# Gate logits and the last 192 columns of z in one product of the input projection

### Which function is being tuned?

```python
h = rmsnorm(x, norm_mix[l])
u = h @ w_in[l]                     # columns: q, k, v, z (512 each), b, a (4 each), conformer (1024)
y_dn = gated_deltanet(u[..., :o_z], u[..., o_z:o_b], u[..., o_b:o_a], u[..., o_a:o_c], ...)
#                     q, k, v       z                b               a
# gated_deltanet: beta = sigmoid(b), g = -exp(a_log) * softplus(a + dt_bias),
#                 chunked delta rule over q, k, v, beta, g -> o,
#                 o = rmsnorm(o) * o_norm * silu(z)
y_cf = conformer_conv(u[..., o_c:], ...)
x = x + concat([y_dn, y_cf]) @ w_out[l]
x = x + hier_moe(rmsnorm(x), ...)   # top-1 of 4 groups, then top-2 of its 8 experts
```

### Which lines change?

The 8 gate-logit columns lie right behind z in the weights. The product `ba` now takes the last 192 columns of z with them, 200 columns for each tile of tokens, and `z0` and `z1` keep the first 320. The first piece of the weights that is loaded grows by those 192 columns and the z piece shrinks by them. In `take`, ScalarE copies the bank of `ba` with two instructions, one for the z columns of both tiles and one for the logits, and the wait that guards the buffer of z moves there from `z0`.

```diff
+Z_TAIL = 192
+Z_HEAD = DN - Z_TAIL
+BA_TAIL = Z_TAIL + 2 * H
...
-    PIECES = [(4 * DN, DN_COLS)] + [(n * DN, (n + 1) * DN) for n in range(4)]
+    PIECES = [(4 * DN - Z_TAIL, DN_COLS)] + [(n * DN, (n + 1) * DN) for n in range(3)] + [(3 * DN, 4 * DN - Z_TAIL)]
...
+    z_tail = sem("p1_z_tail")
...
             for j in range(2):
                 for k in range(KD):
-                    ins = eng.matmul(dst[:, j * 8:j * 8 + 8], hT[:, k, j * P:(j + 1) * P],
-                                     w_sb[:, k, 4 * DN:DN_COLS], start=(k == 0), stop=(k == KD - 1))
+                    ins = eng.matmul(dst[:, j * BA_TAIL:(j + 1) * BA_TAIL], hT[:, k, j * P:(j + 1) * P],
+                                     w_sb[:, k, 4 * DN - Z_TAIL:DN_COLS], start=(k == 0), stop=(k == KD - 1))
...
-                        ins = eng.matmul(dst[:, :], hT[:, k, j * P:(j + 1) * P], w_sb[:, k, 3 * DN:4 * DN],
-                                         start=(k == 0), stop=(k == KD - 1))
+                        ins = eng.matmul(dst[:, 0:Z_HEAD], hT[:, k, j * P:(j + 1) * P],
+                                         w_sb[:, k, 3 * DN:3 * DN + Z_HEAD], start=(k == 0), stop=(k == KD - 1))
...
             if name == "ba":
-                eng.activation(ba[:, :, :], src[:, 0:16].rearrange("p (j c) -> p j c", j=2), ACT.Copy).then_inc(bank_taken, 1)
+                tails = src[:, 0:2 * BA_TAIL].rearrange("p (j c) -> p j c", j=2)
+                if it.chain:
+                    y_rows.after(eng, it.g * 2 - 1)
+                eng.activation(ZS[nxt][:, :, Z_HEAD:], tails[:, :, 0:Z_TAIL], ACT.Copy).then_inc(z_tail, 1)
+                eng.activation(ba[:, :, :], tails[:, :, Z_TAIL:], ACT.Copy).then_inc(bank_taken, 1)
...
                 j = int(name[1])
-                if it.chain and j == 0:
-                    y_rows.after(eng, it.g * 2 - 1)
-                eng.activation(ZS[nxt][:, j, :], src[:, :], ACT.Copy).then_inc(bank_taken, 1)
+                eng.activation(ZS[nxt][:, j, 0:Z_HEAD], src[:, 0:Z_HEAD], ACT.Copy).then_inc(bank_taken, 1)
```

### Where does the old version spend its time?

How to read it: one execution, slowest core, us unless ns; L and a number is a source line. 1 busy time by engine, 2 the same in 40 slices (tenths; PEclk the granted TensorE clock), 3 DMA queues, 4 the chain that set the end, 5 groups by cost and what they waited for, 6 DMA issues and landing times.

```text
span 2800.7 us, 32132 instructions
## 1 busy us (share of the span) xinstructions
PE 2576.9 (92%) x10966; PEld 1734.4 (62%) x10967; DVE 1311.5 (47%) x2713; ACT 687.5 (25%) x1203; POOL 416.7 (15%) x409
## 2 busy tenths in 40 slices
PE   7999999999999988999998807999999999999998
PEld 6789888888989787666664503444444444444443
DVE  3465564656566577998999231212222212122112
ACT  1232313122231323222222201222222222222222
POOL 0111211111121110000000051111121111111111
PEclk9999999999999999999999758999999999999999
DMA  4000000000000402111111274777757567779993
GB/s 170 16 1 24 23 1 24 1 24 1 24 23 1 143 1 71 68 68 68 68 53 53 83 210 172 267 258 270 270 190 260 196 254 270 267 263 337 349 344 132
DMA packets 90203, 372.17 MB, mean 133 GB/s; under 512 B 13040, under 2 KB 25328, under 8 KB 65520
## 3 DMA queue, kind: packets, MB, share of 16 engines
q1 hardware_dynamic: 60688, 273.14, 27.4%
q0 software_dynamic: 29408, 97.62, 9.4%
HBM read 299.39 MB, written 71.34 MB: 132 GB/s over the span
## 4 chain that ended last, share of the span: by engine, by line
PE 64%; DMA 15%; DVE 8%; issue 7%; POOL 2%; ACT 2%; SPq 0%; POOLq 0%; DVEq 0%; ACTq 0%
PE bank L390 10%; PE bank L1774 7%; PE bank L1755 7%; PE bank L1759 6%; PE bank L1171 6%; PE bank L1136 5%; PE bank L403 4%; DVE conv_out L1327 4%; DMA expert_w<-in_w_down 4%; DMA expert_w<-in_w_gate 4%; DMA expert_w<-in_w_up 3%; DMA out<-normed_sums,entries_now 3%; PE bank L488 2%; PE bank L508 2%; PE bank L512 2%
## 5 line engine op out<-in xcount | busy, mean ns | idle before, releaser
L390 PE MATMUL bank<-hT,mixer_weights 128*128 128x256 f32 x1536 | 379.5, 395 | 0.0
L1755 PE MATMUL bank<-expert_w,gathered_T 128*128 128x512 f32 x736 | 334.9, 609 | 33.7 <-DMA expert_w<-in_w_down 32.7
L1774 PE MATMUL bank<-expert_w,hidden_T 128*128 128x512 f32 x736 | 328.2, 599 | 12.6 <-DVE hidden_T L1849 12.6
L1759 PE MATMUL bank<-expert_w,gathered_T 128*128 128x512 f32 x736 | 323.4, 592 | 0.0
L390 PEld LDWEIGHTS bank<-hT,mixer_weights 128*128 128x128 f32 x1536 | 289.5, 197 | 34.7
L1755 PEld LDWEIGHTS bank<-expert_w,gathered_T 128*128 128x128 f32 x736 | 141.8, 195 | 221.8 <-issue 221.8
L1759 PEld LDWEIGHTS bank<-expert_w,gathered_T 128*128 128x128 f32 x736 | 139.8, 190 | 176.0 <-issue 176.0
L1774 PEld LDWEIGHTS bank<-expert_w,hidden_T 128*128 128x128 f32 x736 | 136.0, 190 | 175.4 <-issue 154.0
L1858 DVE SCALAR_TENSOR_TENSOR sum_rows<-bank,entries_now,residual_rows 128x512 f32<-128x512 f32 x92 | 66.7, 748 | 289.5 <-DMA residual_rows<-x_rows,entries_now 190.7
L1136 PE MATMUL bank<-hT,mixer_weights 128*128 128x256 f32 x896 | 196.0, 380 | 0.7 <-ACT hT L1224 0.7
L1327 DVE SCALAR_TENSOR_TENSOR conv_out<-glu,dw_taps,conv_out 128x256 f32<-128x256 f32 x480 | 192.6, 479 | 0.0
(11 more groups left out here) (276 smaller groups left out, 3395.5 us busy)
## 6 DMA issues: line engine op xcount, KB each, us to landing
expert_w<-in_w_gate SPq DMA_DIRECT2D x64, 1024.0 KB, 7.7
expert_w<-in_w_up SPq DMA_DIRECT2D x64, 1024.0 KB, 7.4
expert_w<-in_w_down SPq DMA_DIRECT2D x64, 1024.0 KB, 7.7
x_group<-in_x SPq DMA_DIRECT2D x16, 1024.0 KB, 5.8
mixer_weights<-in_w_in SPq DMA_DIRECT2D x4, 2048.0 KB, 15.9
residual<-in_x SPq DMA_DIRECT2D x8, 1024.0 KB, 8.9
x_rows<-x_mixed SPq DMA_DIRECT2D x8, 1024.0 KB, 5.1
h_rows<-h_ffn SPq DMA_DIRECT2D x8, 1024.0 KB, 6.8
```

The lines of the kernel that those rows point to most:

```text
L390: ins = eng.matmul(dst[:, (q // 2) * G_TOK:(q // 2 + 1) * G_TOK], w_sb[:, k, c * P:(c + 1) * P], hT[:, k, :], start=(k == 0), stop=(k == K ...
L1755: ins = eng.matmul(bG[:, :], xT[:, k, :], wg[half][:, k, :], start=(k == 0), stop=(k == KD - 1))
L1759: ins = eng.matmul(bU[:, :], xT[:, k, :], wu[half][:, k, :], start=(k == 0), stop=(k == KD - 1))
L1774: ins = eng.matmul(bY[n][:, :], haT[:, q, :], wd[half][:, q, n * HALF:(n + 1) * HALF], start=(q == 0), stop=(q == KE - 1))
```

### What were the times without the change?

| | before |
|---|---|
| median of three runs | 2802.07 us |
| profiled execution, span | 2800.7 us |
| TensorE busy | 2576.9 us (92%) |
| VectorE busy | 1311.5 us (47%) |
| ScalarE busy | 687.5 us (25%) |
| L378, gate logits, 8 columns, x256 | 40.5 us |
| L390, q, k and v, 256 columns, x1536 | 379.5 us |
| L403, z, 512 columns, x256 | 121.9 us |

### What happened to the run time?

Change in run time: -1.1%.

The changed kernel takes 2762.67 us, the median of four runs (2761.16 to 2768.01), against 2801.64 us for the kernel before in the same rounds: a ratio of 0.9886, with a 95% interval of 0.9858 to 0.9914. The profiled execution has a span of 2760.7 us, against 2800.7 us before.

What follows compares the result with a forecast made beforehand. TensorE was taken to bound the first pass: 4.4 plus 1.8 less 1.3 us, about 5 us in each of seven groups, 35 us, and about 4 us in the prologue, made 39 us: 2763 us, between 2747 and 2785.

Steps and rivals of the forecast that it cites:

- Columns are cheap in a narrow product: Gate product and z on TensorE, per group: 18.9 us before, 14.5 us with 192 z columns joined, 4.4 us less.
- The clock behind the gate product: First q fill behind the gate logits: 200-column records hold the clock that 8-column records lower, 1.8 us more saved per group.
- Waits: Shortened z fills bring waits at the group's end, where ScalarE has 0.81 us to spare after Silu: 1.3 us off.
- The sum: About 5 us saved in each of seven groups, 35 us, and about 4 us in the prologue: 39 us.
- The strongest way to a slower kernel: Wide gate product at the lower clock costs 11 us, not 4.7, and second-tile waits open: 2826 us; slower given 0.03.

### Why the time came out as predicted, and where the steps did not

The main cause is the narrow product. In each group, 32 records of 8 gate columns took 4.6 us of a TensorE that is busy nearly all the time, and with them the clock fell from 2.4 to 1.2 GHz, so that the first q fill behind them (eight records of 256 columns) took 3.5 us in place of 1.7. Given 192 columns of z, the records take 5.5 us and the clock holds, and z is 5.2 us shorter. With the joining alone undone, the same z columns computed beside the gate columns in a product of their own, the kernel took 2825.7 us, slower than the 2808.51 us of the kernel before in those rounds, where the change in its own rounds is 1.1% faster.

The steps of the prediction, for one group:

- **Columns are cheap in a narrow product, 4.4 us: the size right, the reason only in part.** The gate product was to go from 4.68 to 5.6 us and went to 5.49; z was to go from 14.2 to 8.9 us and went from 8 fills of 1.78 us to 8 of 1.13, 9.0 us. But the 4.68 us were not all the price of records: at the full clock the 8-column records start 0.112 us apart, which is 3.6 us for 32, and the other 1.1 us are the lower clock, which fell while they ran. The prediction counted that loss behind the product only. With 120 columns of z in place of 192 in the joint product, 128 columns in all, 32 records took 3.65 us, also 0.112 us apart, and the seven groups took 3.5 us less than in the change, so the gain does not go by the number of columns moved. The Trainium skill, "TensorE: Matmul & The Clock Gate", section "LDWEIGHTS (loading the stationary operand)", says that the time to load the stationary operand goes by its columns, 107 ns for 128 by its formula. At the full clock the trace comes near it: every record here has a load of its own, and 112 ns lie between two records of 8 columns as between two of 128. At the lower clock the 8-column records start 213 ns apart, twice the formula's time.
- **The clock behind the gate product, 1.8 us: right.** The q fill went from 3.55 to 1.72 us. The row that the prediction compared it with, from the group without gate logits, was a Conformer product of the same shape and not the q fill itself; the estimate held all the same. With the gate product widened and z left whole, so that TensorE has more columns than before, the kernel still took 2790.71 us against 2808.51; the granted clock over gate product and q fill in group 2 was 1.00 there, and in the kernel before it fell from 1.00 to 0.52 within the gate product and was 0.50 in the fill. The same page of the Trainium skill, section "What's actually happening", states two levels of this clock, 1.2 and 2.4 GHz, and says that the array is throttled unless it is active. The levels agree: eight records of 256 columns take 3.55 us at one and 1.72 us at the other. But here the clock fell with TensorE busy in every part of the gate product, on work that moves few columns.
- **Waits, 1.3 us off: the size about right, the reason only in part.** From the first z fill to the next group TensorE saved 4.15 us of the 5.2 us of z, so 1.05 us came back. The z fills of 1.1 us do cover the links of the serial inverse between which they stand, as forecast. The prediction put the rest on the length of Silu, which ScalarE runs before it copies v_new, a late result of the tile. With Silu cut from 2.76 to 1.06 us the stretch shrank by 0.43 us only. At six of the seven group starts behind it TensorE waits 0.36 to 0.70 us in the change, where the kernel before shows no wait, and still 0.24 to 0.58 us with Silu cut; its first product there needs the squares of q and k, and at three of the six the profile names them as what it waited for. By the rows, what is left of the wait is the table load and the squares that follow v_new on ScalarE, 2.3 us. (At the seventh, ahead of group 3, the kernel before waited too: 1.94 us, and 3.21 after, with no releaser shown.) In the kernel before, the same cut changed nothing (858.60 against 858.98 us for the seven groups), so it is the shorter fills that uncovered this chain.
- **The step that failed: the clock was followed only behind the gate product.** From the start of a group to the gate product it took 11.15 us in place of 10.26, means over seven groups. In group 2 the granted clock of that stretch was 0.73 after and 0.84 before. So 0.9 us went at a place that the prediction put at nothing; whether the change brings this about is not shown, as single groups took 9.0 to 12.4 us there before and 9.1 to 13.6 us after. Against that stand 0.5 us that the rest of the first tile gained (47.71 against 48.21 us): before, the lower clock lasted beyond the q fill.
- **The sum.** Per group that is 4.71 us (858.98 less 825.99, over seven) where about 5 were forecast, and 3.71 us in the prologue, which projects the first group with no chain beside it, where about 4 were forecast: 36.7 us, less 0.7 in the last group, which projects nothing ahead, 36.0 us at the end of the first pass. The forecast was 39. That the time fell on 2763 us all the same took another 4.0 us from the later passes, which run the same code; between kernels they differed by up to 14 us (1735.5 to 1749.9), so that part is luck: nothing shows it to be the change's.

The strongest way to a slower kernel, a clock that stays low through the wide product, did not come: the gate product took between 5.48 and 5.51 us in all seven groups.

### What carries over to other kernels?

At the same clock a float32 record of 8 columns cost here what one of 128 did, 0.112 us, so such records are the place for columns that another product of the same stationary operand would move; look for such neighbours in the weights. Read the row behind a run of narrow products as well: if the same work takes twice as long there as elsewhere and the granted clock is lower, the narrow work may have cost clock too. Here widening it paid even with 192 columns computed twice, 2790.71 us against 2808.51. And a filler between the links of a serial chain that gets shorter can uncover the other engines' chains; look for the place where they have the least time to spare.

### What was not expected of the hardware?

The start of a group, up to the gate product, ran slower in every kernel with a shortened z (means of 11.15 us in the change, 11.71 with gate columns and z columns in two products, 11.20 with 120 columns of z in the joint product and 10.71 with Silu cut short) than in every kernel with a whole one (10.26 us before, 10.03 with the gate product widened alone, 10.24 before with Silu cut short). The clock makes the difference between groups: in the change the two groups with a granted clock of 1.00 in this stretch took 9.18 and 9.07 us, the slowest, at 0.66, took 13.62. Single groups of all these kernels spread from 8.9 to 14.3 us, and each kernel was profiled once, so this is a tendency and not a price. That the waits just ahead cause it was not shown: the short Silu took 0.43 us from the stretch ahead and 0.44 us from this one, too little beside that spread. The stretch begins with narrow work of its own, 16 records of one column and four of four, and in group 2 of the kernel before the clock fell just behind them with no idle time shown; whether these records bring the clock down as the 8-column ones do was not tested. It stays open.
